# Tail tokens' attention dealt into the first steps, down projections in two halves mixed with the up projections

## The chip, the cores and the metric

The kernel runs on the 8 NeuronCores of one Trainium2 chip. Each pair of cores shares one of four sequences of the batch; a core owns eight segments of 512 tokens of it. The engines of a core are TensorE (PE), VectorE (DVE), ScalarE (ACT), GpSimd (POOL) and SyncE (SP, which issues the DMAs here). The metric is the device time of the slowest core in microseconds, lower is better.

## The reference, cut to what matters

```python
def reference(x, ...):                       # x: (4, 8192, 1024) float32
    h = rms_norm(x, norm_mix_g)
    z = h @ w_in                             # u_a, v_a, q, k, v, forget logits
    out_a = spatial_gating(gelu(u_a), gelu(v_a), ...)
    out_b = forgetting_attention(q, k, v, f_logit)   # 8 heads of 64, causal, decayed
    x = x + concat([out_a, out_b]) @ w_out
    a = rms_norm(x, norm_ffn_g) @ w_up       # 1024 -> 2 * 2816
    a = depthwise causal conv, width 3, over a, + b_conv
    g, val = split(a)
    x = x + (silu(g) * val) @ w_down         # 2816 -> 1024
    return rms_norm(x, norm_final_g)
```

## The kernel before, in words

Each core runs two phases. The **front** projects all 8192 positions of its sequence to keys and values, its own 4096 also to queries and gates, and leaves them in DRAM (`ksc`, `vsc`, `qsc`, `oasc`) with the other weights in bfloat16 (`wosc`, `wusc`, `wdsc`).

Then comes the **tail tokens' attention**. The width-3 convolution of a segment needs the two tokens ahead of it, which another core owns in half of the cases; so each core computes 16 such tokens (NT) itself. `h_scores(hp)` and `h_values(hp)` run over four head pairs, each against all 64 key blocks, in a stage of their own. `load_h` brings the keys and values of one head pair (2 MB and 2.1 MB) into two buffers; VectorE adds the decay into `SH`, ScalarE takes the exponential into `PH`.

Then come 1152 **attention steps** (class `Steps`). A step is one block of 128 keys against the 512 queries of a segment, for a head pair: `scores(s)` on TensorE, the exponential on ScalarE (L788), `values(s)` on TensorE two steps later (PV_LAG). Segment i has 4 x (8i + 8) steps. VectorE and GpSimd multiply the values with decay weights, once per chunk of four key blocks; keys and values come in rings (NKR, NVR buffers).

Between the steps TensorE does the **linear work**, in an order that class `Plan` lays down as a list of pieces with costs. One unit is one matmul of 512 columns. For segment i: OT (transposes of the attention's output), WO (output projection, 8 pieces of 8 units), T (transposes of the normed activations), UP (22 chunks of 2 x 8 units), and DN (8 pieces of 22 units, the whole contraction over 22 blocks). In the first segment each chunk also has AT, the tail tokens' part of the up projection, and the WH and TH pieces. The order before is UP of segment i, OT and WO of segment i + 1, DN of segment i, T of segment i + 1. `Plan.target(s)` gives the units that are to be done by step s: a constant rate from step `begin` on, such that all pieces ahead of the last segment's OT are done with the last step. The rest is the tail of the run, with no attention beside it.

Each linear piece c uses PSUM bank 6 + c % 2 and waits until piece c - 2 is copied out (`s_le`). UP pieces are copied by ScalarE into one of four `AG` buffers (L764); GpSimd puts the two halo tokens in; VectorE does the three taps (L1127, L1131, L1134), ScalarE the tanh (L778), VectorE the gate in two operations (L1081, L1084) into ACTT. WO and DN pieces are added to the residual X by VectorE (L1075). The normed activations HB lie in the same memory as the tap buffers Y. Every engine runs one program in order; where its linear work stands among the steps follows from the plan's `fin`. SyncE fills a ring WR of four half-megabyte slots with weights: an UP chunk takes one, half an output projection two. A load waits until the piece that last read its slots is done (`load_w`).

Of the kernel before, what the change touches and what calls it, by code (L numbers as in the profile page):

```python
# [13 lines left out]
D = 1024  # L14
# [3 lines left out]
NS = 8  # L18
# [23 lines left out]
N_ABANK = 6  # L42

# [62 lines left out]

class Plan:
# [3 lines left out]
    def __init__(self, st, begin, tail):  # L111
# [8 lines left out]
        for i in range(NS):  # L120
            for j in range(NCH):
                if i == 0:
                    c.append((("AT", 0, j, 0), 2))
                c += [(("UP", i, j, a), 8) for a in range(2)]
            if i + 1 < NS:
                c += [(("OT", i + 1, n, 0), 2.2) for n in range(2)]
                for n in range(2):
                    c += [(("WO", i + 1, n, t), 8) for t in range(4)]
            for t in range(4):
                c += [(("DN", i, t, n), NCH) for n in range(2)]  # L130
            if i + 1 < NS:
                c += [(("T", i + 1, t, 0), 2.2) for t in range(4)]
        self.kinds = [k for k, _ in c]
# [26 lines left out]
def build_nc():  # L160
# [23 lines left out]
    with contextlib.ExitStack() as es:  # L184
# [72 lines left out]
        with contextlib.ExitStack() as eh:  # L257
            KH = [T("KH%d" % i, [128, SEQ], BF16, eh) for i in range(2)]
            VH = [T("VH%d" % i, [128, NB * VW], BF16, eh) for i in range(2)]
            SH = [T("SH%d" % i, [128, NB * NT], F32, eh) for i in range(2)]  # L260
            BH = [T("BH%d" % i, [128, NB, 8], F32, eh) for i in range(2)]
            PH = [T("PH%d" % i, [128, NB * NT], BF16, eh) for i in range(2)]
# [4 lines left out]
        OB = [T("OB%d" % i, [128, 4, 512], BF16) for i in range(2)]  # L267
# [12 lines left out]
        HB = [Y[i][:, :].bitcast(BF16) for i in range(4)]  # L280
        DMP = AG[0][:, 0:512].bitcast(BF16)
# [58 lines left out]
        def sync_engine(sp):  # L340
# [117 lines left out]
            def load_h(hp):  # L458
                if hp >= 2:
                    sp.wait_ge(s_hpv, hp - 1)  # L460
                sp.dma_start(out=KH[hp % 2][:, :], in_=ksc[hp]).then_inc(s_kh[hp % 2], 16)
                sp.dma_start(out=VH[hp % 2][:, :], in_=vsc[hp]).then_inc(s_vh[hp % 2], 16)
# [32 lines left out]
            def w_free(q):  # L495

                i, r = q // 26, q % 26
                if r < 4:
                    return plan.index[("WH", 0, r // 2, 0)] if i == 0 else plan.index[("WO", i, r // 2, 3)]
                return plan.index[("UP", i, r - 4, 1)]  # L500

            wq = [0]

            def load_w(done):

                while wq[0] < 26 * NS:
                    q = wq[0]
                    r = q % 26
                    n = 2 if r < 4 else 1
                    if q >= 4:  # L510
                        need = w_free(q + n - 1 - 4)
# [3 lines left out]
                    if r < 4:  # L515
                        sp.dma_start(out=wr_half(q).rearrange("p k c -> p (k c)"), in_=wosc[r // 2]).then_inc(s_w[q % 4], 16)
                    else:
                        sp.dma_start(out=WR[:, q % 4, :], in_=wusc[r - 4]).then_inc(s_w[q % 4], 16)
                    wq[0] += n

            load_h(0)
            load_h(1)
# [4 lines left out]
            for m in range(NQR):  # L527
                load_q(m)
            load_w(0)
            load_oa(0)  # L530
# [3 lines left out]
            load_h(2)  # L534
            load_h(3)
            sp.wait_ge(s_hpv, 4)
            sp.dma_start(out=WD[:].rearrange("p c n -> p (c n)"), in_=wdsc).then_inc(s_wd, 16)
# [7 lines left out]
            for s in range(NST + 1):  # L545
                if s < NST:
# [1091 lines left out]
```

## Time and profile before

| | us |
|---|---|
| median of 3 runs | 3027.6 (3026.74 to 3029.09) |
| the profiled execution, time | 3033.89 |
| its span, slowest core (core 2) | 3032.4 |
| spans of the other cores | 3012.0 to 3026.8 |
| TensorE busy in the span | 2487.8 (82%) |
| VectorE busy | 1945.0 (64%) |
| ScalarE busy | 1809.0 (60%) |
| GpSimd busy | 528.1 (17%) |

The mean granted clock of TensorE on the slowest core is 0.923 of full speed. Busy shares over the whole span mix stages with different limits, so the trace is read by stretches of time: the front, the tail tokens' attention, the steps, the tail.

### The profile page before, as it was taken

How to read it: one execution, taken by the hardware profiler on the slowest of the kernel's cores; microseconds unless marked ns; L12 is line 12 of the kernel's file. 1: busy time of each engine (PE TensorE's matmuls, PEld its weight loads, DVE VectorE, ACT ScalarE, POOL GpSimd, SP SyncE). 2: the span in 40 equal slices, each digit the busy share in tenths (PEclk: the TensorE clock that was granted, in tenths of full speed). 3: DMA queues.
4: the chain of work that ended last, by engine and by line, in shares of the span. 5: the costliest groups of instructions: out<-in, count | busy, mean ns of one | idle time of the engine just before them, and what ended most of it. 6: DMA issues, size and time to landing. Idle time of an engine off the chain costs nothing.

```text
span 3032.4 us, 66082 instructions; the slowest of 8 cores (3012.0 to 3032.4 us)
## 1 busy us (share of the span) xinstructions
PE 2487.8 (82%) x20968; PEld 1134.3 (37%) x21326; DVE 1945.0 (64%) x3452; ACT 1809.0 (60%) x2350; POOL 528.1 (17%) x644
## 2 busy tenths in 40 slices
PE   2588899883587779889989988898889889888866
PEld 1244444442443334333433433343334334333322
DVE  2566666662247773796399359837963993697585
ACT  2455555541366667776777777777777777775221
POOL 0000000000112222232223222222322332232010
PEclk9799977995779999999999999999999999999899
DMA  7677776636523322443153225323431532342220
GB/s 210 180 214 201 202 202 197 196 121 212 208 75 99 123 76 78 121 139 106 45 173 111 85 82 159 94 75 124 139 104 52 172 104 85 96 140 95 66 91 28
DMA packets 233837, 384.93 MB, mean 127 GB/s; under 512 B 18704, under 2 KB 181008, under 8 KB 230304
## 3 DMA queue, kind: packets, MB, share of 16 engines
q1 hardware_dynamic: 233504, 380.69, 40.8%
q8 instruction: 185, 3.03, 0.4%
q14 instruction: 148, 1.21, 0.1%
HBM read 319.15 MB, written 61.47 MB: 126 GB/s over the span
## 4 chain that ended last, share of the span: by engine, by line
PE 41%; DVE 32%; issue 15%; ACT 5%; DMA 3%; SPq 2%; DVEq 2%; ACTq 0%; POOL 0%; PEldq 0%; POOLq 0%
PE PS L1510 10%; DVE Y L1131 8%; DVE Y L1127 8%; PE PS L1417 6%; PE PS L1397 6%; PE PS L1248 6%; PE PS L1458 4%; PE PS L1243 4%; DVE Y L1081 4%; PE PS L1500 3%; DVE VP L1028 2%; DVE ACTT L1084 2%; ACT AG L764 2%; ACT PT L788 1%; DMA WST<-w_in 1%
## 5 line engine op out<-in xcount | busy, mean ns | idle before, releaser
L788 ACT ACTIVATE PT<-PS 128x1024 bf16<-128x1024 f32 (+3 forms) x1152 | 1112.9, 995 | 307.7 <-PE PS L1397 255.1
L1500 PE MATMUL PS<-HT,WR 128*128 128x512 bf16 x2633 | 731.4, 394 | 165.5 <-ACT AG L764 107.1
L1187 POOL TENSOR_TENSOR VP<-VR,WG 128x520 bf16<-128x520 bf16 x288 | 382.1, 1327 | 1410.2 <-ACT WG L701 805.6
L1397 PE MATMUL PS<-QR,KR 64*128 64x512 bf16 (+2 forms) x2304 | 452.1, 388 | 64.9 <-ACT PT L788 52.7
L1417 PE MATMUL PS<-VP,PT 128*128 128x65 bf16 x8832 | 485.3, 197 | 11.3 <-DVE OB L1046 10.3
L1417 PEld LDWEIGHTS PS<-VP,PT 128*128 128x128 bf16 x8832 | 351.9, 99 | 256.6 <-issue 254.3
L764 ACT COPY AG<-PS 128x512 f32<-128x512 f32 x352 | 206.7, 593 | 340.3 <-DVE Y L1081 319.7
L1500 PEld LDWEIGHTS PS<-HT,WR 128*128 128x128 bf16 x2816 | 233.6, 100 | 376.2 <-issue 233.7
L1510 PE MATMUL PS<-WD,ACTT 128*128 128x512 bf16 x1330 | 335.8, 378 | 8.8 <-DVE ACTT L1084 4.8
L1205 POOL COPY AG<-AHALO 128x2 f32<-128x2 f32 x352 | 155.2, 456 | 1039.0 <-DVE Y L1081 745.7
L1028 DVE TENSOR_TENSOR VP<-VR,WG 128x520 bf16<-128x520 bf16 x288 | 207.6, 721 | 180.1 <-PE PS L1417 167.3
L1127 DVE TENSOR_SCALAR Y<-AG,WC,BC 128x512 f32<-128x512 f32 x352 | 284.0, 807 | 52.2 <-ACT AG L764 43.7
L1397 PEld LDWEIGHTS PS<-QR,KR 64*128 64x128 bf16 x2304 | 114.2, 93 | 519.3 <-issue 513.8
L1131 DVE SCALAR_TENSOR_TENSOR Y<-AG,WC,Y 128x512 f32<-128x512 f32 x352 | 274.8, 781 | 37.4 <-DVE Y L1127 0.9
L1134 DVE SCALAR_TENSOR_TENSOR Y<-AG,WC,Y 128x512 f32<-128x512 f32 x352 | 271.0, 770 | 37.1 <-DVE Y L1131 0.5
L1248 PE MATMUL PS<-HTA,WIN 128*128 128x512 bf16 x744 | 206.6, 433 | 91.2 <-DVE VSTG L919 89.5
L1075 DVE TENSOR_TENSOR X<-X,PS 128x512 f32<-128x512 f32 (+1 forms) x130 | 89.3, 687 | 298.9 <-PE PS L1510 186.5
L1243 PE MATMUL PS<-WIN,HTA 128*128 128x512 bf16 (+1 forms) x1568 | 265.0, 323 | 5.1 <-ACT HTA L601 2.9
L1243 PEld LDWEIGHTS PS<-WIN,HTA 128*128 128x128 bf16 x1600 | 123.6, 100 | 143.8 <-issue 51.1
L1510 PEld LDWEIGHTS PS<-WD,ACTT 128*128 128x128 bf16 x1408 | 118.2, 97 | 105.9 <-issue 7.4
L1248 PEld LDWEIGHTS PS<-HTA,WIN 128*128 128x128 bf16 x768 | 79.2, 108 | 189.6 <-issue 144.4
L666 ACT CAST KSTG<-PS 128x512 bf16<-128x512 f32 x64 | 37.9, 593 | 181.5 <-PE PS L1248 181.5
(155 smaller groups left out, 2015.5 us busy)
## 6 DMA issues: line engine op xcount, KB each, us to landing
WR<-wusc SPq DMA_DIRECT2D x176, 512.0 KB, 3.8
VR<-vsc SPq DMA_DIRECT2D x288, 130.0 KB, 2.5
KR<-ksc SPq DMA_DIRECT2D x288, 128.0 KB, 2.3
XA<-x SPq DMA_DIRECT2D x15, 2048.0 KB, 13.6
WST<-w_up SPq DMA_DIRECT2D x44, 512.0 KB, 7.4
WR<-wosc SPq DMA_DIRECT2D x16, 1024.0 KB, 5.2
X<-x SPq DMA_DIRECT2D x8, 2048.0 KB, 9.3
out<-X SPq DMA_DIRECT2D x32, 512.0 KB, 5.2
```

What stands on the lines that cost most here:

```text
L788: a.activation(out=PT[s % NPT][:, :, d * 128:512], in_=sc[:, :, d * 128:512], func=AF.Exp).then_inc(s_exp, 1)
L1028: v.tensor_tensor(out=VP[0][n % NPR][:, :].rearrange("p (b c) -> p b c", b=8), in0=VR[n % NVR][:, :].rearrange("p (b c) -> p b c", b=8), i ...
L1127: v.tensor_scalar(out=Y[u % 4][:, :], in0=AG[u % 4][:, 2:514], scalar1=WC[:, cj, 2:3], scalar2=BC[:, cj:cj + 1], op0=ALU.mult, op1=ALU.add ...
L1131: v.scalar_tensor_tensor(out=Y[u % 4][:, :], in0=AG[u % 4][:, 1:513], scalar=WC[:, cj, 1:2], in1=Y[u % 4][:, :], op0=ALU.mult, op1=ALU.add ...
L1134: v.scalar_tensor_tensor(out=Y[u % 4][:, :], in0=AG[u % 4][:, 0:512], scalar=WC[:, cj, 0:1], in1=Y[u % 4][:, :], op0=ALU.mult, op1=ALU.add ...
L1187: p.tensor_tensor(out=VP[1][n % NPR][:, :].rearrange("p (b c) -> p b c", b=8), in0=VR[n % NVR][:, :].rearrange("p (b c) -> p b c", b=8), i ...
L1243: i = pe.matmul(b[:, 0:w], lhsT=ht[:, k, t * 128:(t + 1) * 128], rhs=WIN[:, k, c0:c0 + w], start=(k == 0), stop=(k == 7))
L1248: i = pe.matmul(b, lhsT=WIN[:, k, c0:c0 + 128], rhs=ht[:, k, :], start=(k == 0), stop=(k == 7))
L1397: r = pe.matmul(PSUM[:, o + d * 128:o + 512], lhsT=KR[n % NKR][kr, (kb % 4) * 128:(kb % 4 + 1) * 128], rhs=QR[m % NQR][kr, d * 128:512], s ...
L1417: r = pe.matmul(PSUM[:, o:o + 65], lhsT=PT[s % NPT][:, e, q * 128:(q + 1) * 128], rhs=VP[q // 2][n % NPR][:, (kb % 4) * VW + 65 * e:(kb % ...
L1500: r = pe.matmul(b, lhsT=WR[:, q % 4, k * 256 + y * 128:k * 256 + (y + 1) * 128], rhs=HT[:, k, :], start=(k == 0), stop=(k == 7))
L1510: r = pe.matmul(b, lhsT=ACTT[:, k, x * 128:(x + 1) * 128], rhs=WD[:, k, y * 512:(y + 1) * 512], start=(k == 0), stop=(k == NCH - 1))
```

## The change

Four things are edited.

- The tail tokens' attention has no stage of its own any more. It is cut into 16 units (head pair, half of the keys, head), and unit u has its scores in step 8 + 4u, its addition one step later, its exponential two and its values three steps later. Its buffers are half as large, and it uses the PSUM banks of the linear work. Linear work starts at step 78 (`H_END`) instead of 36. The load of the down weights WD moves into the loop, behind the last unit.
- DN becomes DA (contraction blocks 0 to 10, 11 units) and DB (blocks 11 to 21, 11 units), each added to X by itself. DA pieces of segment i stand behind its UP chunks 12 to 14 and 17 to 21, DB pieces behind UP chunks 1 to 8 of segment i + 1. OT of segment i + 1 stands behind chunk 14 and its WO pieces behind chunks 15 to 19.
- Norms follow: the squares, the norm of segment i + 1 and the final norm of segment i - 1 are done between UP chunks; HB gets memory of its own (HBT).
- The WR ring's order follows the plan (`up_slot`, `wo_slot`); PT has 5 buffers for 6, and the key, value, and VP rings 3 (keys and values had 4).

```diff
+H_FIRST, H_EVERY, H_UNITS = 8, 4, 16
+H_END = H_FIRST + H_EVERY * H_UNITS + 6
+KA = 11
+DB_AT = (1, 2, 3, 4, 5, 6, 7, 8)
+DA_AT = (12, 13, 14, 17, 18, 19, 20, 21)
+OT_AT = 14
+WO_AT = (15, 15, 16, 16, 17, 18, 18, 19)
+def up_slot(i, j):
+    return 4 + 26 * i + (j if j < 16 or i + 1 == NS else j + 2 if j < 18 else j + 4)
+def wo_slot(i, n):
+    return 2 * n if i == 0 else 4 + 26 * (i - 1) + 16 + 4 * n
...
                 c += [(("UP", i, j, a), 8) for a in range(2)]
-            if i + 1 < NS:
-                c += [(("OT", i + 1, n, 0), 2.2) for n in range(2)]
-                for n in range(2):
-                    c += [(("WO", i + 1, n, t), 8) for t in range(4)]
-            for t in range(4):
-                c += [(("DN", i, t, n), NCH) for n in range(2)]
+                if i and j in DB_AT:
+                    d = DB_AT.index(j)
+                    c.append((("DB", i - 1, d // 2, d % 2), NCH - KA))
+                if j in DA_AT:
+                    d = DA_AT.index(j)
+                    c.append((("DA", i, d // 2, d % 2), KA))
+                if i + 1 < NS:
+                    if j == OT_AT:
+                        c += [(("OT", i + 1, n, 0), 2.2) for n in range(2)]
+                    c += [(("WO", i + 1, d // 4, d % 4), 8) for d in range(8) if WO_AT[d] == j]
             if i + 1 < NS:
                 c += [(("T", i + 1, t, 0), 2.2) for t in range(4)]
+        c += [(("DB", NS - 1, t, n), NCH - KA) for t in range(4) for n in range(2)]
...
-    plan = Plan(st, st.last[3] + 5, ("OT", NS - 1, 0, 0))
+    plan = Plan(st, H_END, ("OT", NS - 1, 0, 0))
-    NPT, NKR, NVR, NPR, NQR = 6, 4, 4, 3, 3
+    NPT, NKR, NVR, NPR, NQR = 5, 3, 3, 3, 3
...
+            def load_h(y):
+                hp, z = y // 2, y % 2
+                if y >= 2:
+                    sp.wait_ge(s_hpv, 2 * (y - 2) + 2)
...
+                u, r = divmod(s - H_FIRST - 4, H_EVERY)
+                if r == 0 and 0 <= u < H_UNITS and u % 2:
+                    if u // 2 + 2 < 8:
+                        load_h(u // 2 + 2)
+                    if u == H_UNITS - 1:
+                        sp.wait_ge(s_obh, 4)
+                        sp.wait_ge(s_oht, 1)
+                        sp.dma_start(out=WD[:].rearrange("p c n -> p (c n)"), in_=wdsc).then_inc(s_wd, 16)
...
+            def tails(s):
+                u, r = divmod(s - H_FIRST, H_EVERY)
+                if r == 0 and 0 <= u < H_UNITS:
+                    h_scores(u)
+                u, r = divmod(s - H_FIRST - 3, H_EVERY)
+                if r == 0 and 0 <= u < H_UNITS:
+                    h_values(u)
...
-                if i + 1 < NS and x < 2:
-                    norm_sq(i + 1, 2 * x + y)
-                if x and y == 0:
-                    final_sq(i, x - 1)
+                        if i and x in (3, 5, 7, 9):
+                            final_sq(i - 1, (x - 3) // 2)
...
+                        if y == 1 and x in (5, 9):
+                            final_rs(i - 1, (x - 5) // 4)
+                        if y == 0 and x in (6, 7, 10):
+                            final(i - 1, (6, 7, 10).index(x))
...
+                        if x == 20:
+                            if y == 0:
+                                norm_rs(i + 1)
+                            else:
+                                norm_back(i + 1, 0)
+                                norm_back(i + 1, 1)
+                        if x == 21 and y == 0:
+                            norm_back(i + 1, 2)
+                            norm_back(i + 1, 3)
...
-                    elif kind == "DN":
-                        if i == 0 and x == 0 and y == 0:
+                    elif kind == "DA" or kind == "DB":
+                        if kind == "DA" and i == 0 and x == 0 and y == 0:
                             pe.wait_ge(s_wd, 16)
-                        for k in range(NCH):
+                        lo, hi = (0, KA) if kind == "DA" else (KA, NCH)
+                        for k in range(lo, hi):
```

## Rows read from the trace of the kernel before

**Rows 1.** Stretches: start:end, length, busy us of PE, PEld, DVE, ACT, POOL; clock, DMA, GB/s

```profile
709.30:805.50 96.20, 36.24 (x1044) 31.22 (x1048) 19.75 (x25) 8.48 (x10) 0.41 (x1) 0.62 0.73 250
805.50:924.30 118.80, 97.24 (x959) 50.37 (x966) 55.05 (x129) 85.30 (x108) 28.11 (x25) 0.80 0.36 119
...
1221.70:2775.50 1553.80, 1384.78 (x12409) 594.10 (x12639) 1099.74 (x1670) 1138.22 (x1438) 413.68 (x489) 0.97 0.35 110
...
1787.00:1952.00 165.00, 143.02 (x1257) 59.84 (x1278) 148.14 (x208) 117.10 (x157) 47.19 (x67) 0.98 0.42 133
1975.00:2050.00 75.00, 73.81 (x686) 31.75 (x697) 24.20 (x44) 57.64 (x66) 17.32 (x12) 1.00 0.22 69
2775.50:3032.40 256.90, 190.66 (x832) 82.53 (x844) 163.91 (x267) 57.79 (x102) 18.08 (x46) 0.91 0.20 66
```

**Rows 2.** The same for the attention exponentials (L788), one per step: (x) counts the steps

```profile
805.50:924.30 118.80, 70.23 (x78) 0.80 0.36 119
905.40:1118.80 213.40, 100.62 (x106) 0.94 0.32 98
1221.70:2775.50 1553.80, 887.02 (x912) 0.97 0.35 110
1776.10:1791.50 15.40, 6.20 (x6) 0.89 0.08 25
1787.00:1952.00 165.00, 88.32 (x93) 0.98 0.42 133
1975.00:2050.00 75.00, 50.59 (x51) 1.00 0.22 69
```

**Rows 3.** Groups, 1221.7 to 2775.5 us: xcount | busy us, mean ns | idle

```profile
L1127 DVE TENSOR_SCALAR Y<-AG,WC,BC 128x512 f32<-128x512 f32 x262 | 225.7, 861 | 24.2 <-ACT AG L764 18.8 <-DVE ACTT L1084 0.4
...
L1134 DVE SCALAR_TENSOR_TENSOR Y<-AG,WC,Y 128x512 f32<-128x512 f32 x261 | 199.4, 764 | 27.6 <-DVE Y L1131 0.5
...
L1084 DVE TENSOR_TENSOR ACTT<-Y 128x512 bf16<-128x512 f32 x129 | 89.4, 693 | 13.8 <-DVE Y L1081 0.5
...
L1075 DVE TENSOR_TENSOR X<-X,PS 128x512 f32<-128x512 f32 x81 | 55.6, 687 | 172.1 <-PE PS L1510 107.4 <-PE PS L1458 64.7
```

**Rows 4.** Who waited for whom there: us in total, times, longest

```profile
ACT AG L764 <- DVE Y L1081: 218.9, 114, 4.1
...
PE PS L1500 <- ACT AG L764: 60.7, 62, 2.8
PE PS L1397 <- ACT PT L788: 42.0, 77, 2.7
```

**Rows 5.** Groups of instructions, 709 to 806 us, the tail tokens' attention

```profile
L1369 PE MATMUL PS<-VH,PH 128*16 128x65 bf16 x512 | 22.3, 218 | 4.5 <-issue 3.2 <-ACT PH L692 1.3
...
L692 ACT ACTIVATE PH<-SH 128x1024 bf16<-128x1024 f32 x8 | 8.1, 1050 | 91.0 <-PE PS L1369 64.4 <-DVE SH L991 26.6
```

**Rows 6.** The chain that ended last: start us, us, what it went through

```profile
716.11 12.24 SPq L475
...
810.26 12.42 DMA VR<-vsc
```

**Rows 7.** DMA issues, 700 to 860 us: xcount, KB each, median us to landing

```profile
WD<-wdsc SPq DMA_DIRECT2D x1, 5632.0 KB, 19.3
```

**Rows 8.** Who waited for whom, 905 to 1119 us, first segment's up projections

```profile
PE PS L1500 <- DVE AHALO L1117: 36.2, 20, 4.6
```

**Rows 9.** The timeline: start us, us, engine, line, what [idle before <- releaser]

```profile
1785.58 1.16 PE L1500 MATMUL PS<-HT,WR 128*128 128x512 bf16 x3 [2.73 <-ACT HT L745]
```

**Rows 10.** DMA issues of the whole run, from the page

```profile
WR<-wusc SPq DMA_DIRECT2D x176, 512.0 KB, 3.8
```

**Rows 11.** The chain that ended last, in the tail

```profile
2845.46 3.21 PE PS L1500 x7
...
2849.67 0.56 DVE Y L1127
```

**Rows 12.** The timeline, start of the last down projection

```profile
2985.22 33.61 PE L1510 MATMUL PS<-WD,ACTT 128*128 128x512 bf16 x152 [1.02 <-DVE ACTT L1084]
```

More of the change, by code:

```diff
@@ L493, in load_oa @@
                 sp.dma_start(out=OUTT[:, 0:4, :], in_=oasc[:, :, i * SEG:(i + 1) * SEG].rearrange("h p t -> p h t")).then_inc(s_oain, 16)
[L495 to L500, printed above, removed]
+            places = []
+            for n in range(2):
+                places.append((wo_slot(0, n), 2, wosc[n], plan.index[("WH", 0, n, 0)]))
+            for i in range(NS):
+                for j in range(NCH):
+                    places.append((up_slot(i, j), 1, wusc[j], plan.index[("UP", i, j, 1)]))
+                    if i + 1 < NS and j in (15, 17):
+                        n = (j - 15) // 2
+                        places.append((wo_slot(i + 1, n), 2, wosc[n], plan.index[("WO", i + 1, n, 3)]))
+            w_free = {}
+            for q, n, _, c in places:
+                for z in range(n):
+                    w_free[q + z] = c
             wq = [0]
             def load_w(done):
[L506 to L509, printed above, removed]
+                while wq[0] < len(places):
+                    q, n, src, _ = places[wq[0]]
                     if q >= 4:
-                        need = w_free(q + n - 1 - 4)
+                        need = max(w_free[q - 4], w_free[q + n - 5])
                         if need >= done:
@@ L1089, in linear @@
                 if kind == "WO":
-                    if i and x == 0 and y == 1:
-                        gate(22 * i - 1)
                     if x == 0 and y == 0:
@@ L1169, in vector_engine @@
                 lin += 1
-            final_rs(NS - 1)
-            for t in range(4):
-                final(NS - 1, t)
+            for g in range(2):
+                final_rs(NS - 1, g)
+                final(NS - 1, 2 * g)
+                final(NS - 1, 2 * g + 1)
         def gpsimd_engine(p):
@@ new lines, in h_values @@
+            def h_values(u):
+                hp, z, e = u // 4, u // 2 % 2, u % 2
+                y = u // 2
+                if e == 0:
+                    pe.wait_ge(s_vh[y % 2], 16 * (y // 2 + 1))
+                if hp and z == 0 and e == 0:
+                    pe.wait_ge(s_obh, hp)
+                pe.wait_ge(s_ph, u + 1)
+                for kb in range(32):
+                    r = pe.matmul(bank(7)[0:NT, 65 * e:65 * e + 65], lhsT=PH[u % 2][:, kb * NT:(kb + 1) * NT],
+                                  rhs=VH[y % 2][:, kb * VW + 65 * e:kb * VW + 65 * e + 65],
+                                  start=(z == 0 and e == 0 and kb == 0), stop=(z == 1 and kb == 31), skip_group_check=True)
+                r.then_inc(s_hpv, 1)
```

260 lines of the change are left out of this document (119 added, 141 removed).

## The prediction, made before the changed kernel was run

> **What bounds the kernel now.** I read the time by stretches first, then how many attention steps each holds, then who waits for whom inside the two kinds of stretch. All sums are made on the profiled execution: span 3032.4 us on its slowest core, 3033.9 us as a time; the median of the runs is 3027.6 us, so a sum is scaled by 3027.6/3033.9 = 0.998 at its end.
>
> The front ends at 709.3 us and the change leaves it alone. Then come 96.2 us for the tail tokens' attention, in which TensorE is busy 36 us at a mean clock of 0.62 and ScalarE 8 us, while the DMA engines are busy 73% [rows 1]: they load 16.6 MB of keys and values and little runs beside them. The 1152 attention steps start at 805.5 and end at 2775.5, and a tail of 256.9 us follows. Steps 0 to 77 take 118.8 us; from 1221.7 on, 912 steps take 1553.8 us, 1.704 us each [rows 1, 2].
>
> These 1.704 us are a mean of two regimes. In a stretch of down and output projections, 51 steps take 75 us, 1.47 us each, with TensorE busy 73.8 of 75 us and VectorE 24. In a stretch of up projections, 93 steps take 165 us, 1.77 each, with VectorE busy 148 (90%) and TensorE 143, while the plan deals TensorE the same 3.7 units (one unit is one 512-column matmul) per step in both [rows 1, 2]. One chunk of up projections costs VectorE 2 x (0.86 + 2 x 0.77) for the three taps (the second is like the third) and 2 x 0.69 for the gate, 6.2 us [rows 3]. ScalarE's copies wait for VectorE's gate (218.9 us), and TensorE for those copies (60.7 us) or for the exponentials (42 us) [rows 4]. So TensorE bounds the one kind and VectorE the other: VectorE is overfull half of the time and idle the other half.
>
> **The change, part by part.** The plan's arithmetic, from the costs in the code: before, 4139.4 units are dealt at 3.706 per step from step 36 and 781.2 are left for the tail; after, 4060.4 units at 3.777 from step 78, and 860.2 are left.
>
> (1) *Tail tokens' attention.* The stage of 96.2 us goes. Left of it is about 6 us from the front's end to the first exponential, for the first key, value and query loads: 90 us less. The work goes into steps 8 to 76: 16 units, each one mask matmul, 32 of 16 columns and 32 of 65, two VectorE operations and one exponential of half the size. TensorE pays about 22.3/16 = 1.4 us for the values and some 0.9 for the rest; ScalarE about half of 1.05 us [rows 5]. With nothing else dealt, a step takes 1.1 us: it is bound by the exponential. I take 1.33 us for the 66 steps from 12 to 77 (from below 1.26 by ScalarE's extra; from above 1.7 if TensorE's 2.3 us per four steps all show).
>
> The moved loads count too. SyncE issues 9.7 MB before it reaches the loop, among them keys for only 12 steps (3 buffers in place of 4). Before, it stood 12.2 us at one value load with the queue full [rows 6]. I put the fourth chunk's keys at 742 us where step 12 would want them at 729: 13 us of waiting. The load of WD (5.6 MB, 19.3 us to landing [rows 7]) is now in the loop after step 76, and keys issued behind it come after it; before, a load issued at 810.3 landed 12.4 us later in that way [rows 6]. Steps 84 on wait for it; I take 8 us (bounds 0 and 15). The sum: 715.5, step 12 at 742, step 78 at 830, step 84 at 848 us. Before, step 78 stood at 924.3, but with 156 units of linear work done (34 us of TensorE), which now come later; that is in the higher rate.
>
> The rule of the Trainium skill ("DMA: Bandwidth & Descriptors", Queues, rings and completion order) is that each DMA engine takes descriptors in ring order, whichever buffer they fill. The landing behind WD agrees; without the rule the 13 and 8 us would be near nothing and the time 21 us lower.
>
> (2) *First segment.* From step 84, output projection and norm bring the first up projection (step 110) to about 898 us. Before, 106 steps of its up projections take 213.4 us [rows 1, 2], and TensorE waits 36.2 us in 20 pieces for the halo's eviction on VectorE [rows 8]: 9.7 us a chunk. Now 12 chunks stay as they were (116 us); the other ten have 11 units or a projection of 8 units or two between them, some 170 us with the output projection in it, less 20 to 25 where the waiting is covered: 262 us, plus the weight wait below. With the drain behind it step 258 stands at 1180 us.
>
> (3) *Mixing.* Down pieces of 11 units stand in 16 of 22 chunks, which then last 27 units or 7.1 steps, 10.6 us of TensorE, against VectorE's 6.2 + 0.7 for the add and some 1.3 for the value products: it fits. The floor per step is TensorE's 1.47 + 0.07 x 0.216 = 1.483 us. The other engines' work per step is 1099.7/912 = 1.21 us on VectorE, plus 8 more adds of 0.69 per segment (0.03), and 1138.2/912 = 1.25 on ScalarE [rows 1, 2]: 77% each at 1.6 us. On top of the floor per segment of 160.3 steps (238 us):
> - the drain at the transposes: before, TensorE stands 2.7 us for the last HT copy [rows 9], and the six steps around it take 15.4 us in place of 8.8 [rows 2]. Now the second transpose also needs the bank of a down piece whose add is queued on VectorE behind three taps and a gate: 10 us;
> - *a new wait*: up chunk 20 of each of seven segments needs the ring slot that the last output projection piece, issued directly ahead of it, frees. The load takes 3.8 us to land [rows 10], and the scores and values of the next steps are queued behind the waiting matmul: 3.7 us;
> - output transposes 2.5 us; chunks 9 to 11, which hold no down piece but the final norms (16 units are 6.4 us of TensorE, VectorE needs 7 and more): 5 us.
> Together 259 us a segment, 1.615 us a step. 894 steps from 1180: the attention ends at 2624 us.
>
> The shared port speaks against this: the same tap takes 0.86 us beside attention and 0.56 us in the tail, where GpSimd multiplies no values [rows 3, 11]. A rule of the Trainium skill ("SBUF — State Buffer", Who interferes with whom) is that one of the two engines then blocks for the other's whole instruction. A mixed chunk holds 1.8 value products where it held 1.1; by the rule a chunk costs VectorE some 0.4 us more, by the row's mean nothing. Either fits in the 2.4 us spare of a mixed chunk, so the sum is the same.
>
> (4) *Tail.* Before: 22 chunks from 2845.5 to 2985.2 us, 6.35 us each, bound by VectorE; then the down projection and the end [rows 11, 12]. After: 7 chunks of segment 6 with 5 down pieces and 8 output projections (7 x 6.2 + 13 x 0.69 + norms 8 = 60, about 64 us), transposes 8, 22 chunks with 16 adds and the final norms 156, half a down projection 22, the end 14: 264 us against 256.9. Down work hides under the taps, but 8 chunks less are done in the steps.
>
> Sum: 2624 + 264 = 2888 us of span, 2889.5 as a time, x 0.998 = 2884 us.
>
> **Rivals.** *A: TensorE bounds throughout.* The waits of (3) get absorbed (ScalarE and VectorE have 23% spare), 1.56 us a step: 894 x 0.055 = 49 us less, 2835. For it: 1.47 is held without a gap in the pure stretch. Against: two banks only, every queue in order.
> *B: the mean stays.* The up groups wait for taps and adds as often as now, 1.704 a step: 80 us more, 2963 us. Only the tails' stage is gained. For it: the waits of [rows 4] are latency as much as load.
> *C: slower.* Pieces alternate between two banks. The second up group of a chunk needs the bank of the down piece ahead of it, whose add stands behind taps and a gate on VectorE. The halo pieces stand like that, and TensorE pays 1.8 us for each [rows 8]. At 1.8 us for each of the 120 mixed down pieces it is 216 us more: 3100. It decides from 1.2 us a piece, which uses up the 144 us of gain. Against: a down piece is 11 units long, 4.3 us of steps, where a halo piece has 2.
> *D: the change doesn't do what it says*, for instance because value loads through 3 buffers stall VectorE at each large load and eat the gain: near 3028.
>
> **Chances.** Forecast (1.59 to 1.66 a step, 2860 to 2930) 0.46, A 0.22, B 0.22, C 0.06, D 0.02, other 0.02. A measurement tells 0.2% (6 us) from no change. Faster 0.92, same 0.02, slower 0.06. The low end is A with 1.26 for the tails' steps and 15 us off the tail: 2815. The high end is B, 2965. What lies beyond, C and part of the others, is under 2 in 10.
>
> **What would show it.** Right: first exponential near 715 us, step 78 near 830, a gap before step 12 ended by a key load, one after step 84 ended by WD; no stretch of the steps with VectorE over 90% or under 40%; 1.6 us a step; waits of about 3.7 us of the up matmul for WR at seven places; last exponential near 2624, a tail of 264. Wrong: up matmuls that wait for the adds in total by 100 us or more (C), a rate of 1.7 (B), or a first exponential later than 730.

## The result, and the profile after

| | before | after |
|---|---|---|
| median | 3027.2 | 3039.3 |
| ratio to before, 95% interval | | 1.0039 (1.0025 to 1.0053) |
| profiled execution, time | 3033.9 | 3039.3 |
| its span, slowest core | 3032.4 (core 2) | 3037.7 (core 3) |
| first exponential of a step | 805.5 | 708.8 |
| step 258 | 1261.4 | 1196.7 |
| last step | 2775.7 | 2743.3 |
| tail | 256.7 | 294.4 |

In some executions one die shows a lower granted clock and the time is some per cent longer; all medians and ratios here are of the other executions.

The changed kernel is 0.4% slower, where 2884 us and a range of 2815 to 2965 were predicted. The first attention step starts 96.8 us earlier (90 were forecast). By step 258, 64.7 us of that are left, by the last step 32.4, and the longer tail takes more than that.

Stretches of the changed kernel, slowest core: start:end, length, busy us of PE, PEld, DVE, ACT, POOL with instruction counts, then granted clock, DMA share, GB/s. They answer to [rows 1].

```profile
1196.70:2743.30 1546.60, 1394.18 (x12420) 589.49 (x12418) 1115.11 (x1735) 1124.94 (x1402) 400.58 (x471) 0.95 0.35 108
2743.30:3037.70 294.40, 211.29 (x921) 89.85 (x917) 207.31 (x353) 69.86 (x121) 26.19 (x58) 0.90 0.20 68
1764.00:1864.00 100.00, 97.16 (x862) 41.06 (x860) 75.93 (x117) 77.81 (x97) 27.66 (x33) 0.95 0.36 108
```

The exponentials alone, one per step, answer to [rows 2]:

```profile
745.10:840.00 94.90, 57.81 (x65) 0.89 0.57 185
1196.70:2743.30 1546.60, 879.90 (x894) 0.95 0.35 108
```

Where down pieces stand between up chunks the mixing does what it was meant to do: from 1764 to 1864 us TensorE is busy 97.2 of 100 us, VectorE 76%, ScalarE 78%, and the 63 steps of that stretch take 1.59 us each. The kernel before had two regimes, with VectorE 90% and 32% busy [rows 1]. Yet the 894 steps from 1196.7 on take 1.730 us each. What is lost lies in a few places of each segment, and the list of waits names them (1200 to 2640 us, five segments; us in total, times, longest), against [rows 4]:

```profile
PE PS L1549 <- DVE X L1110: 50.2, 25, 6.2
...
PE PS L1549 <- DMA WR<-wusc: 19.4, 5, 5.5
PE PS L1549 <- ACT AG L791: 18.7, 5, 5.7
```

L1549 is the matmul of an up chunk, L1110 the addition to X that frees its bank. The 25 waits are five per segment: not one for every down piece. Two places of each segment hold some 44 of the 50 us, chunk 6 (2.4 to 3.2 us a time) and chunk 21 (4.4 to 6.2 us), and both stand behind norm work on VectorE. The largest, with the ring wait right ahead of it, is this timeline of one segment (start us, us, engine, line, operation, and in brackets the idle time before it and what ended it):

```profile
1994.87 1.74 SPq L551 DMA_DIRECT2D WR<-wusc  x4
...
1998.41 1.38 PE L1549 MATMUL PS<-HT,WR 128*128 128x512 bf16 x3 [3.62 <-DMA WR<-wusc]
...
2006.66 0.16 DVE L1091 TENSOR_SCALAR ST<-ST 128x4 f32<-128x4 f32 x1
...
2010.53 0.17 DVE L854 SCALAR_TENSOR_TENSOR ST<-ST 128x4 f32<-128x4 f32 x1
...
2010.94 0.55 DVE L1160 TENSOR_SCALAR Y<-AG,WC,BC 128x512 f32<-128x512 f32 x1 [0.24 <-DVE ST L854]
...
2013.13 0.68 DVE L1116 SCALAR_TENSOR_TENSOR Y<-AG,Y 128x512 f32<-128x512 f32 x1
...
2014.53 3.27 DVE L1095 SCALAR_TENSOR_TENSOR HBT<-X,ST,G 128x1024 bf16<-128x1024 f32 x2
...
2017.72 0.68 DVE L1065 TENSOR_TENSOR VP<-VR,WG 128x520 bf16<-128x520 bf16 x1
2018.33 0.67 DVE L1110 TENSOR_TENSOR X<-X,PS 128x512 f32<-128x512 f32 x1
...
2019.15 1.01 PE L1549 MATMUL PS<-HT,WR 128*128 128x512 bf16 x2 [5.62 <-DVE X L1110]
```

The next segment's norm is worked out on VectorE between the copies of chunks 20 and 21: a reciprocal square root of twelve small operations, each needing the one before it (2006.66 to 2010.70), then, behind the taps and the gate, two products of 1024 columns (3.27 us), then a value product. The addition of a down piece stands behind all of that at 2018.33, and the up matmul that needs its bank waits 5.62 us. Those matmuls carry the scores of the next steps behind them, so ScalarE and the attention stand too.

A wait also costs something after it has ended. These are one group of four up matmuls ahead of the wait and one behind it:

```profile
2011.59 1.02 PE L1549 MATMUL PS<-HT,WR 128*128 128x512 bf16 x4
...
2020.64 1.89 PE L1549 MATMUL PS<-HT,WR 128*128 128x512 bf16 x4
```

and this the stretch behind the wait (as above; the last three numbers are clock, DMA share, GB/s):

```profile
2019.00:2022.00 3.00, 2.85 (x8) 0.78 (x9) 2.69 (x8) 1.02 (x1) 0.00 (x0) 0.50 0.04 10
```

The granted clock is 0.50, the lower of its two levels (1.2 of 2.4 GHz), after TensorE stood 5.6 us. Over the whole steps its mean is 0.95, and 0.97 before [rows 1]. Per step, TensorE's idle time falls from 0.185 us before to 0.170, but its busy time rises from 1.518 to 1.559 us, of which the higher rate of units explains 0.015. The other 0.026 us, some 23 us in 894 steps, is my estimate of what the lower clock adds; no run isolates it.

The final norms make the same kind of lump in chunks 5 to 7 and 9 to 12 of every segment but one. Here ScalarE's copy of an up piece waits for its `AG` buffer, which VectorE frees late:

```profile
1871.82 0.16 DVE L1101 TENSOR_SCALAR ST<-ST 128x2 f32<-128x2 f32 x1
...
1875.61 0.16 DVE L854 SCALAR_TENSOR_TENSOR ST<-ST 128x2 f32<-128x2 f32 x1
...
1878.21 1.28 DVE L1105 SCALAR_TENSOR_TENSOR X<-X,ST,GF 128x1024 f32<-128x1024 f32 x1
...
1882.18 0.68 DVE L1116 SCALAR_TENSOR_TENSOR Y<-AG,Y 128x512 f32<-128x512 f32 x1
...
1882.96 0.59 ACT L791 COPY AG<-PS 128x512 f32<-128x512 f32 x1 [6.50 <-DVE Y L1116]
...
1883.80 0.58 PE L1549 MATMUL PS<-HT,WR 128*128 128x512 bf16 x1 [4.75 <-ACT AG L791]
```

I read the segment chunk by chunk from the start times of the exponentials: what a group of steps takes beyond the TensorE floor of 1.483 us a step, mean of segments 1 to 5 (my working, from some 160 steps a segment).

| place in the segment | after | allowed in the prediction |
|---|---|---|
| transposes (behind chunk 21, and chunk 0) | 8.7 | 10 |
| chunks 6 and 7 (first final norms) | 4.5 | 0 |
| chunks 11 and 12 (later final norms) | 7.5 | 5 |
| chunk 15 (output transposes) | 2.6 | 2.5 |
| chunk 20 (wait for WR) | 5.5 | 3.7 |
| chunk 21 (norm ahead of the down addition) | 5.6 | 0 |
| all other chunks | 6.4 | 0 |
| sum | 40.8 | 21 |

One kind of wait in the list above is new against the kernel before, whose list for the steady steps has none of it: value products that wait for their load. The chain that ended last goes through such loads twice in the steady steps, for 3.7 us at 1212 us and here:

```profile
POOL VP L1231 <- DMA VR<-vsc: 39.1, 8, 7.2
```

```profile
1340.74 8.87 DMA VR<-vsc
```

This load was issued behind one of 2 MB for X and one of 1 MB of output weights, and landed after 8.9 us, where the median is 2.5 us. The value ring has 3 buffers now and had 4. No run gives the fourth back, so what it is worth isn't shown.

The start shows two waits. The chain that ended last, ahead of step 11 (718.9 to 742.7 us) and ahead of step 84 (start us, us, what it went through), answers to [rows 6]:

```profile
712.02 6.29 SPq L566
721.44 17.63 DMA VR<-vsc
```

```profile
842.16 20.93 DMA VR<-vsc
```

At the first, SyncE spends 9.6 us on the eight small loads of L566 before the fourth chunk's keys go out at 720.9 us and its values at 721.4. VectorE multiplies these values five steps ahead of their use (`V_AHEAD`), and what stands behind that product in its queue is needed sooner:

```profile
739.24 0.70 DVE L1065 TENSOR_TENSOR VP<-VR,WG 128x520 bf16<-128x520 bf16 x1 [27.10 <-DMA VR<-vsc]
...
743.51 0.60 PE L1464 MATMUL PS<-VP,PT 128*128 128x65 bf16 x8 [24.22 <-DVE OB L1083]
```

L1083 is the normalisation of the first head pair, and TensorE's values of the second head pair wait for it; the tail tokens' addition, which ScalarE needs ahead of the exponential of step 11, stands in the same queue. So a load for step 12 stops the steps from step 11 on, and through values, not keys. SyncE's own queue at the second wait:

```profile
841.22 0.32 SPq L592 DMA_DIRECT2D WD<-wdsc  x1
...
842.16 0.32 SPq L504 DMA_DIRECT2D VR<-vsc  x1
```

The value load issued 0.9 us behind the 5.6 MB of WD lands 20.9 us later. The rule cited in the prediction from the Trainium skill ("DMA: Bandwidth & Descriptors", Queues, rings and completion order), ring order whichever buffer is filled, agrees with it.

### The profile page after: what moved, and what is told of

Read it like the earlier page. It is cut to its first block, busy times and chain, and to the rows that moved or that the text cites. A ratio compares the mean times of both kernels' runs of the same rounds, so it can differ in the third digit from the quotient of the medians.

```text
span 3037.7 us, 66903 instructions; the slowest of 8 cores (3018.7 to 3037.7 us)
## 1 busy us (share of the span) xinstructions
PE 2500.3 (82%) x21326; PEld 1133.9 (37%) x21326; DVE 2014.5 (66%) x3636; ACT 1823.0 (60%) x2358; POOL 524.9 (17%) x644
## 4 chain that ended last, share of the span: by engine, by line
PE 49%; DVE 25%; issue 14%; ACT 5%; DMA 4%; DVEq 1%; SPq 1%; ACTq 0%; POOL 0%; PEldq 0%; POOLq 0%
PE PS L1549 13%; PE PS L1444 8%; PE PS L1464 8%; PE PS L1560 6%; PE PS L1292 5%; DVE Y L1164 4%; DVE Y L1160 3%; PE PS L1507 2%; DVE Y L1116 2%; PE PS L1287 2%; DMA VR<-vsc 2%; ACT AG L791 1%; DVE X L1110 1%; ACT PT L821 1%; DMA WST<-w_in 1%
## 5 line engine op out<-in xcount | busy, mean ns | idle before, releaser
L1549 PE MATMUL PS<-HT,WR 128*128 128x512 bf16 x2816 | 789.8, 401 | 193.8 <-DVE X L1110 102.7
L1231 POOL TENSOR_TENSOR VP<-VR,WG 128x520 bf16<-128x520 bf16 x288 | 366.5, 1273 | 1813.2 <-PE PS L1464 955.8
L1160 DVE TENSOR_SCALAR Y<-AG,WC,BC 128x512 f32<-128x512 f32 x352 | 217.4, 618 | 308.0 <-ACT AG L791 303.0
L1549 PEld LDWEIGHTS PS<-HT,WR 128*128 128x128 bf16 x2816 | 240.5, 101 | 423.6 <-issue 270.5
L1560 PE MATMUL PS<-WD,ACTT 128*128 128x512 bf16 x1408 | 369.1, 381 | 9.1 <-DVE ACTT L1119 6.8
L1065 DVE TENSOR_TENSOR VP<-VR,WG 128x520 bf16<-128x520 bf16 x288 | 225.7, 784 | 156.2 <-PE PS L1464 79.0
L1167 DVE SCALAR_TENSOR_TENSOR Y<-AG,WC,Y 128x512 f32<-128x512 f32 x352 | 293.2, 833 | 38.3 <-DVE Y L1164 1.9
L1164 DVE SCALAR_TENSOR_TENSOR Y<-AG,WC,Y 128x512 f32<-128x512 f32 x352 | 288.3, 819 | 37.9 <-DVE Y L1160 0.9
L1249 POOL COPY AG<-AHALO 128x2 f32<-128x2 f32 x352 | 165.4, 486 | 657.9 <-DVE Y L1116 541.3
L1287 PE MATMUL PS<-WIN,HTA 128*128 128x512 bf16 (+1 forms) x1600 | 254.1, 314 | 2.9 <-ACT HTA L638 2.9
L1110 DVE TENSOR_TENSOR X<-X,PS 128x512 f32<-128x512 f32 (+1 forms) x194 | 131.7, 682 | 47.6 <-PE PS L1507 28.4
```

The costliest lines, as they stand in the source:

```text
L1160: v.tensor_scalar(out=Y[u % 4][:, :], in0=AG[u % 4][:, 2:514], scalar1=WC[:, cj, 2:3], scalar2=BC[:, cj:cj + 1], op0=ALU.mult, op1=ALU.add ...
L1164: v.scalar_tensor_tensor(out=Y[u % 4][:, :], in0=AG[u % 4][:, 1:513], scalar=WC[:, cj, 1:2], in1=Y[u % 4][:, :], op0=ALU.mult, op1=ALU.add ...
L1167: v.scalar_tensor_tensor(out=Y[u % 4][:, :], in0=AG[u % 4][:, 0:512], scalar=WC[:, cj, 0:1], in1=Y[u % 4][:, :], op0=ALU.mult, op1=ALU.add ...
L1231: p.tensor_tensor(out=VP[1][n % NPR][:, :].rearrange("p (b c) -> p b c", b=8), in0=VR[n % NVR][:, :].rearrange("p (b c) -> p b c", b=8), i ...
L1287: i = pe.matmul(b[:, 0:w], lhsT=ht[:, k, t * 128:(t + 1) * 128], rhs=WIN[:, k, c0:c0 + w], start=(k == 0), stop=(k == 7))
L1549: r = pe.matmul(b, lhsT=WR[:, q % 4, k * 256 + y * 128:k * 256 + (y + 1) * 128], rhs=HT[:, k, :], start=(k == 0), stop=(k == 7))
```

## The experiments

The question was where the 150 us between the predicted span (2888) and the measured one (3037.7) went. My theory after the result: the norm work of VectorE, placed ahead of copies and additions that TensorE waits for. The rivals: mixing as such costs what it gains (a shortage of banks at every down piece, rival C); the ring wait; the waits of the start.

### The two halves of the change

*mix_only*: the changed kernel with the tail tokens' attention in a stage of its own again.

```diff
-    plan = Plan(st, H_END, ("OT", NS - 1, 0, 0))
+    plan = Plan(st, st.last[3] + 5, ("OT", NS - 1, 0, 0))
...
+            for u in range(H_UNITS):
+                tails_exp(u)
...
-                tails(s)
```

> The changed kernel with the tail tokens' attention taken out of the steps again: its 16 units run one after the other ahead of step 0, all their loads and WD's are issued there, and the linear work starts at step 36. Left of the change: the mixed order of down, up and output projections, the norms between the chunks, the rings. Theory N (the mixed pieces cost little, but the norms' VectorE work and the weight wait between up chunks give the gain back): the steps pay per unit of linear work what before's pay (1553.8 us for 3380 units, 0.46 us), the steps hold 79 units less (36 us less) and the tail is 37 us longer, so 3025 to 3040 us, the same as before. Rival M (each of the 120 mixed down pieces waits for its bank): also near 3030, but with waits of the up matmuls for the adds at nearly every mixed chunk. Rival S (the mixing is good and only the start-up of the changed kernel eats the gain): under 3000 us.

*tails_only*: the kernel before with the tail tokens' attention dealt into steps 8 to 76, its order of linear work kept.

```diff
-    plan = Plan(st, st.last[3] + 5, ("OT", NS - 1, 0, 0))
+    plan = Plan(st, H_END, ("OT", NS - 1, 0, 0))
...
-    NPT, NKR, NVR, NPR, NQR = 6, 4, 4, 3, 3
+    NOB = 3
+    NPT, NKR, NVR, NPR, NQR = 5, 3, 3, 3, 3
```

> The kernel before with only the tail tokens' attention dealt into steps 8 to 76 (16 units, half-size buffers, 3 key and value buffers, linear work from step 78, WD loaded behind the last unit; a third OB buffer, without which VectorE and TensorE would wait for each other). Order of the projections and place of the norms as before. Theory N: the 97 us of the stage are gained, 24 are lost to the load queue ahead of step 12 and 14 behind WD, and the 156 units that before does in steps 36 to 77 now come later (28 to 60 us): 3000 to 3025 us. Rival S (start-up eats it all): 3025 or more. A gain of 90 us or more (under 2940) would say that the later start of the linear work costs nothing.

Measured: *mix_only* 1.0157 (1.0125 to 1.0188), 3077 us where 3025 to 3040 were expected, and *tails_only* 0.9984 (0.9968 to 1.0000), 3026 us. The exponentials of *mix_only*:

```profile
1261.00:2782.90 1521.90, 878.98 (x895) 0.96 0.34 108
2782.90:3075.30 292.40, 0.34 (x1) 0.91 0.20 69
```

and of *tails_only*:

```profile
1206.20:2767.30 1561.10, 869.92 (x893) 0.97 0.35 109
2767.30:3023.90 256.60, 0.38 (x1) 0.91 0.20 66
```

Mixing alone makes the kernel 1.6% slower. Its steps reach step 258 when those of before do (1261.0 against 1261.4 us), end 7 us later, and its tail of 292.4 us is 35.7 us longer. Dealing the tails' work alone gains almost nothing: at step 258 it is 55 us ahead of the kernel before, at the last step 8 us, for the 156 units that were done in the first 78 steps now raise the rate of the later ones. The two don't add up: together they would make 1.4%, and 0.4% is measured. Why the halves cost less together than apart, no run shows.

The rates, 1.696 us a step before, 1.732 after, 1.704 in *mix_only* and 1.748 in *tails_only*, belong to 3.706, 3.777, 3.635 and 3.85 units a step. Worked out as in the prediction (with 1.468 us for what it prints as 1.47), their TensorE floors are 1.468, 1.483, 1.453 and 1.50. What lies above the floor is 0.23 to 0.25 us a step in all four: mixing did not lower it. The prediction had 0.13 for the changed kernel.

### The ring wait

*wo_early*: the last two pieces of the output projection one chunk earlier, so that the slots for chunk 20's weights come free a chunk sooner.

```diff
-WO_AT = (15, 15, 16, 16, 17, 18, 18, 19)
+WO_AT = (15, 15, 16, 16, 17, 17, 18, 18)
```

> The changed kernel with the last output projection pieces one chunk earlier (chunks 15,15,16,16,17,17,18,18 in place of 15,15,16,16,17,18,18,19), so that the slot of up chunk 20 is free one chunk ahead. Theory N: the waits of TensorE for WR of 3.6 us in each of seven segments go, 25 us less, about 3015 us. If VectorE's norm work takes their place (a wait for another thing at the same spot), 0 to 10 us less. Rival M: no change outside chunk 20, so also up to 25 us less.

Measured: 0.9945 (0.9930 to 0.9960), off the changed kernel 0.9% or 28 us by the ratios and 23 us by the medians. The list of waits in the same stretch has no row for WR any more; the rows of the additions and of ScalarE's copies stay:

```profile
PE PS L1549 <- DVE X L1110: 51.7, 25, 6.5
PE PS L1549 <- ACT AG L791: 18.6, 5, 5.7
```

Chunk 20's excess falls from 5.5 to 1.1 us. Seven waits of 3.9 us (19.4 us for five) are 27 us: within the measurement's error the wait was on the path with its whole length, and nothing took its place. One misplaced piece was the difference between 0.4% slower and 0.5% faster than before.

### The norms

*short_rs*: the changed kernel with the Newton rounds left out of the reciprocal square roots of the two norms in the steps and the tail. It leaves out that part of the computation, nine small dependent operations a call, three calls a segment.

```diff
+            def rsqrt0(x, y):
+                step(v.tensor_scalar(out=y.bitcast(I32), in0=x.bitcast(I32), scalar1=1, scalar2=None, op0=ALU.logical_shift_right))
+                step(v.tensor_scalar(out=y.bitcast(I32), in0=y.bitcast(I32), scalar1=-1.0, scalar2=float(0x5F3759DF), op0=ALU.mult, op1=ALU.add))
...
-                rsqrt(x, ST[:, 57:61], ST[:, 49:53])
+                rsqrt0(x, ST[:, 57:61])
```

> The changed kernel without the three Newton rounds of the reciprocal square root in the norms between the chunks (9 dependent VectorE operations of 0.27 us spacing less, three times per segment); it leaves out that part of the computation, so the norms' scale is rough. Theory N (the norms' chains on VectorE hold up the gate or the add that the next up matmul waits for): 2.4 us x 3 x 8 segments = up to 58 us less, 30 at least: 2980 to 3010. Rival M (waits come from the adds themselves): under 10 us less.

*before_short*: the same taken out of the kernel before (two calls a segment).

> The control for short_rs: the kernel before without the Newton rounds of the same norms (it leaves out that part of the computation). There the next norm stands between down pieces, where VectorE is idle two thirds of the time, and the final norm's root at the transposes. Theory N: its chain costs little there, 0 to 20 us less than before. If the chain costs the same wherever it stands: 35 to 55 us less.

Measured: *short_rs* 0.9848 (0.9827 to 0.9869), 1.9% or 55 us off the changed kernel. *before_short* 1.0017 (1.0004 to 1.0031): nothing gained, where 0 to 20 us were expected. The waits of *short_rs*, with its own line numbers:

```profile
PE PS L1553 <- DVE X L1114: 25.0, 22, 3.7
...
PE PS L1553 <- ACT AG L791: 9.1, 5, 3.1
```

Its exponentials, steps and tail:

```profile
1193.90:2699.20 1505.30, 879.63 (x893) 0.96 0.35 111
2699.20:2983.20 284.00, 0.38 (x1) 0.91 0.21 71
```

In the timeline above the starts of the small operations lie 0.27 us apart. Nine of them, three times a segment, are 7.3 us a segment, 51 us over seven. The steady steps became 41 us shorter and the tail 10 us: these operations were on the path with about their full length. In the kernel before the same kind of chain cost nothing. Its norms stand beside the down projection and the transposes behind it (L1146 and L1154 there), and VectorE is 32% busy in a stretch of projections [rows 1]; that this is why is my reading. The next run tests it: is the norms' price their work or their place?

*norms*: *wo_early* with the same norm work, whole, queued behind the additions of down pieces instead of between the copies of up chunks.

```diff
-                        if y == 1 and x in (5, 9):
-                            final_rs(i - 1, (x - 5) // 4)
...
-                        if x == 20:
-                            if y == 0:
-                                norm_rs(i + 1)
...
+                    d = 2 * x + y
+                    if kind == "DB" and i + 1 < NS:
+                        if d == 5:
+                            final_rs(i, 0)
+                        if d >= 6:
+                            final(i, d - 6)
+                    if kind == "DA" and i + 1 < NS:
+                        if d == 5:
+                            norm_rs(i + 1)
+                            norm_back(i + 1, 0)
```

> wo_early with the norms' VectorE work moved behind the adds of down pieces: the reciprocal root of the next norm and its first product behind the add of the down piece of chunk 19, two products behind that of chunk 20, the final norm's first root and products behind the adds of chunks 6, 7 and 8. Nothing is left out. Theory N: the wait of the up matmul for the add of chunk 20 (5.6 us a segment) and part of the final norms' (4 us) go, 30 to 60 us less than wo_early's 3017: 2957 to 2990. Rival M (the work itself is what VectorE lacks, wherever it stands): within 10 us of wo_early.

Measured: 0.9872 (0.9856 to 0.9888), 25 us off *wo_early*, where 30 to 60 were expected. Its waits:

```profile
PE PS L1555 <- DVE X L1112: 25.1, 20, 3.3
PE PS L1555 <- ACT AG L793: 18.6, 5, 5.7
```

The waits for additions fall from 51.7 to 25.1 us with no instruction removed: for this part of the norms' price it is their place that costs. The copies' waits stay at 18.6: they are around chunk 11, where the second half of the final norm still stands between two up copies, as no down piece of the order lies there. Rival C, a shortage of banks at every down piece, is out: 20 waits of 1.3 us are left for five segments with 80 mixed pieces and more. Moving the norms gives back about half of what leaving their Newton rounds out did (55 us). The wait at chunk 21 is still there, 9.8 us in four waits instead of 27.4 in five.

### The start

*start_fix*: the loads for linear work, which starts at step 78, aren't issued ahead of the loop but at steps 58 and 62, the second buffer of tail keys at step 4, and WD goes in eleven loads of 0.5 MB, six steps apart.

```diff
             load_h(0)
-            load_h(1)
-            load_oa(0)
-            load_w(0)
-            load_x(0)
...
+                if s == 4:
+                    load_h(1)
...
+                if s == 58:
+                    load_oa(0)
+                    load_w(0)
+                if s == 62:
+                    load_x(0)
...
+                    sp.dma_start(out=WD[:, 2 * k:2 * k + 2, :].rearrange("p c n -> p (c n)"), in_=wdsc[:, 2048 * k:2048 * (k + 1)]).then_inc(s_wd, 16)
```

> The changed kernel with its loads dealt out: ahead of the loop only the first keys, values, queries and the first half head pair; the second at step 4, output weights, OUTT and X at steps 58 and 62, and WD in eleven pieces, one every 6 steps from step 78. Theory Q (the two gaps are a transfer queue: 24 us ahead of step 12, 14 to 20 us behind step 80): both go, 35 to 45 us less, 2995 to 3005. If the deferred loads only move the wait (output weights late at step 81), 20 us less. Rival: the gap at step 12 is the tail units' own chain; then 0 to 15 us less.

Measured: 0.9971 (0.9958 to 0.9983), 0.7% or 16 to 21 us off the changed kernel, where 35 to 45 were expected. Step 12 starts at 727.0 instead of 745.1 us, step 84 at 845.1 instead of 866.6. The exponentials show the two waits gone or nearly so, and a new one:

```profile
712.40:727.00 14.60, 10.81 (x12) 0.73 0.90 320
727.00:798.00 71.00, 42.98 (x48) 0.92 0.65 210
798.00:821.90 23.90, 6.86 (x9) 0.69 0.95 297
821.90:845.10 23.20, 14.67 (x16) 0.95 0.25 70
```

and the chain names it:

```profile
798.78 17.35 DMA VR<-vsc
```

Nine exponentials in 23.9 us, with the DMA engines 95% busy: the 4.6 MB issued at steps 58 and 62 stand ahead of a value load. The loads that I had deferred brought a wait of their own.

### Together

*all3*: *norms* and *start_fix* in one kernel.

> start_fix, wo_early and norms together. If the three are independent, the gains add: 38 + 23 + 40 us, about 2940 us. If VectorE takes over as the bound, less than two thirds of that, 2970 or more.

*all4*: *all3* with the loads of steps 58 and 62 spread over steps 14 to 70.

```diff
-                if s == 58:
+                if s in (14, 22):
+                    n = (s - 14) // 8
+                    sp.dma_start(out=wr_half(2 * n).rearrange("p k c -> p (k c)"), in_=wosc[n]).then_inc(s_w[2 * n], 16)
+                    wq[0] = n + 1
+                if s == 30:
                     load_oa(0)
...
+                if s in (38, 46, 54, 62):
+                    t = (s - 38) // 8
+                    sp.dma_start(out=X[0][:, t, :], in_=x_d[SEG + t * 128:SEG + (t + 1) * 128, :]).then_inc(s_x[0], 16)
```

> The three repairs (deferred loads, output projection one chunk earlier, norms behind the adds), with the deferred loads spread over steps 14 to 70 in half and whole megabytes, where start_fix issued 4.6 MB of them at steps 58 and 62 and the steps 60 to 68 took 24 us in place of 10. Theory Q: that gap goes too, 10 to 15 us less than the three together (about 2975): 2960 to 2966. If the wait only moves to the head pairs' loads, no change.

*all4_n2*: *all4* with two Newton rounds instead of three in these norms.

```diff
-                for _ in range(3):
+                for _ in range(rounds):
...
-                rsqrt(x, ST[:, 57:61], ST[:, 49:53])
+                rsqrt(x, ST[:, 57:61], ST[:, 49:53], 2)
```

> all4 with two Newton rounds in place of three in the norms between the chunks (3 dependent operations less in each of three chains per segment; after two rounds the root is right to about 5e-6). Theory N: 3 x 0.27 us x 3 chains x 8 segments = up to 19 us less where all of it was waited for; since two of the three chains now stand behind adds, 6 to 12 us less than all4.

Measured: *all3* 0.9814 (0.9796 to 0.9831), *all4* 0.9777 (0.9757 to 0.9797), *all4_n2* 0.9692 (0.9676 to 0.9707). *all3*'s 2972 us miss the 2940 expected of it because its parts were smaller than expected, not because they overlap. They add up: from the changed kernel's 1.0039, the ring wait takes 0.94%, the norms 0.73%, the start 0.68%, which makes 0.9804 against *all3*'s 0.9814. Spreading the loads brings 0.4% more: in *all4* step 68 starts at 816.1 us, in *start_fix* at 821.9, and step 84 at 839.6 against 845.1. *all4* computes the same as the changed kernel and is 78 us faster (2961.3 against 3039.3), 69 us faster than the kernel before beside it (3030.6). The stretches of *all4_n2*:

```profile
1163.10:2647.50 1484.40, 1374.92 (x12419) 587.29 (x12417) 1109.58 (x1684) 1126.37 (x1401) 386.38 (x471) 0.97 0.36 112
2647.50:2936.40 288.90, 213.82 (x924) 90.41 (x920) 204.88 (x338) 69.93 (x121) 24.09 (x58) 0.90 0.20 70
```

and its waits:

```profile
PE PS L1565 <- ACT AG L803: 19.5, 6, 4.6
```

1.662 us a step, 0.18 above the floor, and 93 us less than the kernel before by the medians (2937.9 against 3030.6 beside it). The prediction's 1.615 isn't reached even here; what is left in the lists are the copies' waits of chunk 11, the transposes and the tail.

## Why the prediction was wrong, point by point

| term | predicted | measured | missed by |
|---|---|---|---|
| step 258, start-up and first segment | 1180 | 1196.7 | +17 |
| 894 steps from there | 1444 | 1546.6 | +103 |
| tail | 264 | 294.4 | +30 |
| span | 2888 | 3037.7 | +150 |

- **Tail tokens' stage.** The stage is gone as forecast, with the first exponential at 708.8 us (715.5 foreseen). The load queue ahead of step 12 was foreseen too: the value load landed at 739.1 us (742 foreseen for the keys) and step 12 stands at 745.1. The wait is 24 us and not 13, since it stops step 11, the steps ahead of it came earlier, and it goes through a value load and VectorE's queue where the prediction names a load of keys. The rest of the delay: the 66 steps from 12 on take 1.47 us each, where 1.33 was taken (bounds 1.26 and 1.7), 9 us more in all; steps 78 to 84 take 24.5 us, not 18, ended by a value load behind WD, where keys behind WD were named; together step 84 is 19 us late.
- **First segment.** 1180 less 848 us was foreseen from step 84, and 1196.7 less 866.6 measured: 332 against 330 us.
- **Mixing: the step that failed.** The sum above the TensorE floor was put at 21 us a segment and measured 41. In the prediction's own words the failed term is the allowance "chunks 9 to 11, which hold no down piece but the final norms ...: 5 us", and the absence of any term for the norm of the next segment in chunks 20 and 21. The final norms cost 12 us a segment (4.5 in chunks 6 and 7, for which there was no term) and the norm lump 5.6 us more: 18 us where 5 were put. I had read in the diff that "norms follow", and had compared VectorE's total work with TensorE's (77% each) where what mattered was its longest uninterrupted chain ahead of a copy that TensorE waits for: twelve operations 0.27 us apart plus two or more products of 1024 columns. *short_rs*, *norms* and the control *before_short* show this cause. What they show of its size is 41 of the 103 us in the steps, which is the Newton rounds alone; that the products of the norms make up more of it is read from the table and the timelines. A further 6 us a segment is spread over the other chunks, where I had nothing, and part of every excess is the lower clock behind a wait; of these no run took anything away by itself.
- **The other allowances.** The ring wait was seen and sized rightly, 3.9 us a time against 3.7 (5.5 with what follows it in its chunk), and *wo_early* shows that it cost about its full length. The transposes (8.7 for 10) and the output transposes (2.6 for 2.5) were right, and where no norm stands in it, a mixed chunk fits under TensorE as claimed (97% busy from 1764 to 1864 us).
- **Tail.** The same lumps, with no steps beside them: 93 us for the rest of segment 6 and the transposes instead of 72, 163 for the 22 chunks (156), 39 for the rest (36). *short_rs* takes 10 of the 30 us away, and *norms* 3 off *wo_early*'s 292.4. *mix_only* shows the same 292.4, so the tail's growth comes from the mixing alone. The remainder of it is located, in the waits of the first 93 us, but no run isolates it.
- **Rivals.** *B* (1.704 a step) was nearest, for the rate: what lies above the TensorE floor stayed as it was. *C*'s sign, waits of up matmuls for additions of 100 us or more, came true to the letter for the whole run:

```profile
L1549 PE MATMUL PS<-HT,WR 128*128 128x512 bf16 x2816 | 789.8, 401 | 193.8 <-DVE X L1110 102.7
```

but with another mechanism than the one it was priced by: in the steady steps it is five waits a segment with nearly all their time in the two behind norm work, not one behind each of 120 down pieces. A sum of waits wasn't the right sign; their number and the instruction queued ahead of the releaser are. *A* is out. *D* is out as the main cause, but its mechanism, value loads through 3 buffers, is there in small: 12.5 us of the slowest core's chain in the steady steps.

## What to carry to other kernels

When work of two kinds is interleaved to even out two engines, compare not only their totals but the longest serial chain of the lighter engine that stands ahead of something the bound engine waits for. A chain of small dependent operations costs its latency there, and cost less, in the kernel before nothing, when it was queued behind the release. And in a ring of buffers, look for the last piece that reads each slot and who uses the slot next: if they are neighbours, the whole latency of the load is on the path, and one place earlier it is gone. A load moved out of the start into a loop is to be cut up and spread, since small loads with a near due time queue behind it.

## What the runs showed that I had not expected

- The time above the TensorE floor was nearly the same, 0.23 to 0.25 us a step, in four kernels of different order and rate. In these four an even load didn't lower it.
- Leaving out one Newton round, three small operations a call, brought 23 us (medians of *all4* and *all4_n2*; 6 to 12 were expected), where three operations by 0.27 us, three calls, eight segments give 19 us at the most. The other 4 us I can't place.
- The first tap takes 0.62 us in the mean of the changed kernel, where it took 0.86 before [rows 3], and the second tap takes 0.84 in place of 0.79. Groups of instructions of the changed kernel, 1221 to 2743 us:

```profile
L1164 DVE SCALAR_TENSOR_TENSOR Y<-AG,WC,Y 128x512 f32<-128x512 f32 x244 | 205.7, 843 | 26.3 <-DVE Y L1160 0.9
L1160 DVE TENSOR_SCALAR Y<-AG,WC,BC 128x512 f32<-128x512 f32 x244 | 150.5, 617 | 220.3 <-ACT AG L791 217.4 <-DVE ST L854 2.1
```

  and the second tap before, which answers to [rows 3]:

```profile
L1131 DVE SCALAR_TENSOR_TENSOR Y<-AG,WC,Y 128x512 f32<-128x512 f32 x261 | 205.2, 786 | 27.6 <-DVE Y L1127 0.5
```

  The three taps together are 2.31 us (the third 0.85) against 2.41 (the third 0.76), nearly the same: what lengthens them has moved from one instruction to another and has not gone. The value products of GpSimd may fall elsewhere among them now; that is a guess, and no run was made on it.

Not tried: the second half of the final norm on another engine or behind another release, which is what the copies' waits of chunk 11 call for, and a tail with an order of its own.
